# Expert weight chunks for gate and up: from halves of a pair to one expert's whole matrix

## The chip, the cores and the metric

The kernel runs on one core of one Trainium2 chip. The time is that of the device, in microseconds, for one launch: 785.94 us, the median of three runs. All numbers are float32.

## The reference

Two layers, each a mixer (linear attention heads and block attention over 256 tokens) followed by a mixture of experts. The change touches the experts alone. Each token goes to two of 16 experts, and each expert is a gated MLP:

```python
for e in range(MOE_N_EXPERTS):                       # 16
    he = jax.nn.silu(t @ w_g[e]) * (t @ w_u[e])      # t: 256 x 1024, w_g and w_u: 1024 x 512
    y = y + comb[:, e:e + 1] * (he @ w_d[e])         # w_d: 512 x 1024; comb is 0 for experts not chosen
```

`w_exp_gate` and `w_exp_up` are (2 layers, 16 experts, 1024, 512), `w_exp_down` is (2, 16, 512, 1024). One expert's matrix is 2 MiB, and a layer reads 16 x 3 of them, 100.7 MB.

## The kernel before

Each layer runs the mixer first and then the expert stage. In the expert stage the 16 experts are taken as eight pairs (0 to 7). The tokens of an expert are gathered into 64 slots; with the two experts of a pair side by side, TensorE's columns are used by both: expert e has rows `e * SLOTS` to `e * SLOTS + 63` of the PSUM bank, and the two matmuls of a step go to different halves of the array (`tile_position`). An input for which an expert had more than 64 tokens would make more rounds; here there is one round, and a layer has eight pairs.

**Chunks.** A pair's weights come in six chunks of 2 MiB (`EXPERT_CHUNKS`, line 83): 0 and 1 for gate, 2 and 3 for up, 4 and 5 for down. Each chunk is a half (the second number of the entry) of the contraction rows of both experts' matrices. In memory a matrix is laid out so that partition p has `KC` = 8 consecutive rows, 16 KB; a half of it is a run of 8 KB, and a chunk has 128 x 2 such runs. `expert_chunk` (line 417) gives the place of chunk j of pair parity k: even pairs use slots 0 to 3 of the ring, odd pairs use `att_buf` (three) and the end of `work` (one); chunks 4 and 5 have one place each, ring slots 4 and 5, for both parities (`EXTRA` = 4 chunks are doubled).

**The matmuls of a pair** (TensorE's `expert_pair`, line 921): gate and up at line 943, 2 kinds x 8 rows x 2 experts = 32 matmuls, each of which the trace shows as two instructions; the transposes of the hidden values at 953; the gather of the next pair's tokens at 895, in three places; and the down matmuls at 972, 16 matmuls for two chunks. Before a chunk's first matmul stands `expert_chunk_in(j)`, the wait for its landing. After a chunk's last matmul `m_free.by(last)` counts it as used. ScalarE's silu waits for the second such count of a pair, VectorE's product for the fourth, and ScalarE's copy of the result for the sixth (for the last pair for the first half of the last row group, `s_ldn`).

**The loads** are issued by SyncE in an order written out by hand (lines 442 to 539). During the mixer, as places come free: pair 0's six chunks and pair 1's chunks 0 to 3. In the expert stage `load_next` (506) waits for each `m_free` count in turn and issues the refill of that place: chunk j < 4 for two pairs later, chunks 4 and 5 for the next pair. For pairs 0 to 2 the order is 0 to 5, for pair 3 it is 0, 1, 4, 5, 2, 3, and for pairs 4 and 5 (`load_turn`) 4 and 5 come first. The last pair's chunk 5 is loaded in two pieces (538). SyncE issues in this order only: a wait holds all that stands behind it. GpSimd stores each pair's result rows to memory (`y_rows`), reads those of the first seven pairs back during the last pair, and VectorE adds them; the last pair's rows are scattered by TensorE at line 989 and added at 1627. The next layer's mixer weights (16 KB runs per partition, line 453) are issued after the read-back.

Of the kernel before, what the change touches and what calls it, by code (L numbers as in the profile page):

```python
# [35 lines left out]
P = 128  # L36
# [4 lines left out]
KC = D_MODEL // P  # L41
# [9 lines left out]
FF = 512  # L51
# [3 lines left out]
SLOTS = 64  # L55
# [27 lines left out]
EXPERT_CHUNKS = [("w_exp_gate", 0), ("w_exp_gate", 1), ("w_exp_up", 0), ("w_exp_up", 1), ("w_exp_down", 0), ("w_exp_down", 1)]  # L83
EXTRA = 4
# [111 lines left out]
def build(nc, a, out):  # L196
    with ExitStack() as ctx:
# [31 lines left out]
        banks = ctx.enter_context(nc.psum_tensor("banks", [P, 8, 512], F32))  # L229
# [47 lines left out]
        xg = view(work, 0, KC, P)  # L277
# [30 lines left out]
        def signal(name, per, ahead=0):  # L308
            return Signal(sem(name), per, ahead)
# [80 lines left out]
        m_xg = signal("gathered_copied", 2)  # L390
# [11 lines left out]
        m_free = signal("expert_chunks_used", RING, ahead=2 * RING)  # L402
# [9 lines left out]
        def slot_in(engine, l, j, loads, half, base):  # L412


            engine.wait_ge(s_slot[j], 16 * ((half if j < EXTRA else base) + ATT_LOADS[j] * l + loads))

        def expert_chunk(k, j, n):

            buf, start = ring, j * RING_ELEMS
            if k == 1 and j < EXTRA:  # L420
                buf, start = (att_buf, start) if j < EXTRA - 1 else (work, RT_END)
            return buf[:, start:start + RING_ELEMS].rearrange("p (e c n) -> p e c n", e=2, n=n)
# [20 lines left out]
        def _(sp):  # L443
# [4 lines left out]
            for l in range(DEPTH):  # L448
# [9 lines left out]
                def load_expert(pair, k, j):  # L458

                    name, hf = EXPERT_CHUNKS[j]  # L460
                    w = a[name][l][bass.ds((pair % PAIRS) * 2, 2)]
                    run = RING_ELEMS // 2
                    src = w.rearrange("e (p c) n -> p e (c n)", p=P)[:, :, hf * run:(hf + 1) * run]
                    dst = expert_chunk(k, j, run)[:, :, 0]
                    done = s_extra[j] if k == 1 and j < EXTRA else s_slot[j]
                    sp.dma_start(dst, src).then_inc(done, 16)

# [79 lines left out]
        def _(pe):  # L547
            mm = nc.tensor.matmul
# [198 lines left out]
            for l in range(DEPTH):  # L747
# [93 lines left out]
                for g in range(2):  # L841
                    for i in range(2):
                        for hh in range(2):
                            h = 4 * g + 2 * i + hh
                            last = weighted_values(4 + g, i, h, 0, st[:, h, :])
# [24 lines left out]
                for j in range(OUT_CHUNKS):  # L870
                    project_out(j, 0, moba_c)
                    last = project_out(j, 1, lin_c + moba_c)
# [48 lines left out]
                def expert_pair(q, k, last_pair=False, turn_next=False):  # L921

                    it = base + 2 * q + k

                    def expert_chunk_in(j):
                        if j >= EXTRA:
                            slot_in(pe, l + 1, j, q * 2 + k + 1, half, base)
                        elif k == 0:
                            slot_in(pe, l + 1, j, q + 1, half, base)
                        else:  # L930
                            pe.wait_ge(s_extra[j], 16 * (half + q + 1))

                    for kind, bank in ((0, 3), (1, 4)):
                        for j in (2 * kind, 2 * kind + 1):
                            if kind == 0:
                                pe.wait_ge(m_xg.sem, m_xg.at(it, j + 1))
                            expert_chunk_in(j)
                            w = expert_chunk(k, j, FF)
                            for c in range(4):
                                for e in range(2):  # L940
                                    r0 = e * SLOTS
                                    row = EXPERT_CHUNKS[j][1] * 4 + c
                                    last = mm(banks[r0:r0 + SLOTS, bank, :], xg[:, row, r0:r0 + SLOTS], w[:, e, c, :],  # L943
                                              start=j % 2 == 0 and c == 0, stop=j % 2 == 1 and c == 3,
                                              tile_position=(0, r0), skip_group_check=True)
                            m_free.by(last)

                    if not last_pair:
                        pe.wait_ge(m_sel.sem, m_sel.at(it, 2))
                        gather(1 - k, 0)  # L950
                    pe.wait_ge(m_h.sem, m_h.at(it, 1))
                    for c in range(FC):
                        last = nc.tensor.transpose(banks[:, 3, c * P:(c + 1) * P], hid[:, c, :], ident)  # L953
                    m_ht.by(last)
                    pe.wait_ge(s_tab.sem, s_tab.at(l, 1))
                    sum_rows(k)
                    if not last_pair:
                        if turn_next:
                            turn_selection(1 - k)
                        gather(1 - k, 1, range(2))  # L960
                    pe.wait_ge(m_htc.sem, m_htc.at(it, 1))
                    for j in (4, 5):
                        expert_chunk_in(j)
                        w = expert_chunk(k, j, D_MODEL)
                        for c in range(2):
                            if last_pair and j == 5 and c == 1:
                                pe.wait_ge(s_row3, 16 * (l + 1))
                            for nh in range(2):
                                for e in range(2):
                                    r0 = e * SLOTS  # L970
                                    row = EXPERT_CHUNKS[j][1] * 2 + c
                                    last = mm(banks[r0:r0 + SLOTS, 5 + nh, :], hid_t[:, row, r0:r0 + SLOTS],  # L972
                                              w[:, e, c, nh * 512:(nh + 1) * 512], start=row == 0, stop=row == FC - 1,
                                              tile_position=(0, r0), skip_group_check=True)
                                if last_pair and j == 5 and c == 1 and nh == 0:
                                    s_ldn.by(last)
                        m_free.by(last)
                    if not last_pair:
                        gather(1 - k, 1, range(2, 4))
                    if not last_pair:  # L980
                        return
                    pe.wait_ge(s_swc.sem, s_swc.at(l, 1))
                    for i in range(4):
                        t, nh = i // 2, i % 2
                        bank = (7, 2)[i % 2]
                        pe.wait_ge(m_yc.sem, m_yc.at(it, nh + 1))
                        if i >= 2:
                            pe.wait_ge(s_xadd.sem, s_xadd.at(l, i - 1))
                        s_z.by(mm(banks[:, bank, :], sel_t[:, t * P:(t + 1) * P], y_e[:, nh * 512:(nh + 1) * 512],  # L989
                                  start=True, stop=True))  # L990
# [719 lines left out]
```

## Time and profile before

| what | value |
|---|---|
| median of three runs | 785.94 us (784.94 to 789.98) |
| the profiled execution's own time | 787.37 us |
| its span, first to last instruction | 785.6 us |
| mean granted TensorE clock | 0.996 |
| TensorE matmul busy | 753.3 us (96%) |
| DMA on SyncE's queue | 29824 packets, 239.21 MB |

The profiled execution is one run; its span is 1.8 us shorter than its time, and its time is 1.4 us longer than the median. TensorE is named PE and its weight loads PEld, VectorE DVE, ScalarE ACT, GpSimd POOL, SyncE SP (SPq is its issuing). Busy time of matmuls is that of a pipelined engine. The expert stage of layer 0 runs from 180 to 393 us, that of layer 1 from 566 to 783 us.

### The profile page before, as it was taken

Reading aid. Unit: us, or ns where it says so; the run is one execution under the profiler, and the core shown is the slowest. Engines: PE = TensorE matmul, PEld = TensorE weight load, DVE = VectorE, ACT = ScalarE, POOL = GpSimd, SP = SyncE. Lnnn points to the kernel's source line nnn. Section 1 sums busy time; section 2 is a strip of 40 time slices with the busy share of each in tenths; the row PEclk is TensorE's granted clock in tenths of the full one; section 3 lists DMA queues with packets and bytes.
Section 4 is the critical chain, followed back from the end, with each engine's and each line's share of the span. In section 5 each row is a group of like instructions: output and inputs, shape, how many; then the busy total and the mean of one; then the engine's idle time right before and its main releaser. Section 6 shows DMA issues by size and latency. Waiting matters only on the chain.

```text
span 785.6 us, 12379 instructions
## 1 busy us (share of the span) xinstructions
PE 753.3 (96%) x5328; PEld 423.6 (54%) x5328; DVE 220.3 (28%) x529; ACT 200.6 (26%) x388; POOL 21.4 (3%) x30
## 2 busy tenths in 40 slices
PE   7999999989999999999799999999899999999996
PEld 6855865874444434443278466668644344434431
DVE  3157735032110101010330865531511010101003
ACT  4144357240110110011233342761401100100010
POOL 0001000000000000000000010000000000000010
PEclk9999999999999999999999999999999999999998
DMA  9937242966999999999896262257599999999994
GB/s 372 400 149 254 85 174 98 388 270 254 420 419 420 422 421 418 419 421 419 342 429 286 108 217 109 108 213 322 215 373 419 421 421 421 421 417 419 420 417 162
DMA packets 34555, 253.07 MB, mean 322 GB/s; under 512 B 3285, under 2 KB 3413, under 8 KB 8144
## 3 DMA queue, kind: packets, MB, share of 16 engines
q1 hardware_dynamic: 29824, 239.21, 74.3%
q0 software_dynamic: 4256, 12.04, 4.1%
q10 hardware_dynamic: 432, 1.19, 0.4%
q8 instruction: 33, 0.54, 0.3%
q14 instruction: 10, 0.08, 0.0%
HBM read 247.74 MB, written 12.58 MB: 331 GB/s over the span
## 4 chain that ended last, share of the span: by engine, by line
PE 77%; DMA 14%; DVE 4%; ACT 3%; issue 1%; SPq 0%; DVEq 0%
PE banks L943 21%; DMA ring<-in_w_exp_down_dram 12%; PE banks L972 12%; PE banks L580 12%; PE banks L572 9%; PE banks L710 7%; PE banks L895 7%; PE banks L630 2%; DMA ring<-in_mixer_weights_dram 1%; PE banks L989 1%; ACT att_buf L1168 1%; PE banks L731 1%; PE banks L953 1%; PE banks L690 1%; PE banks L652 1%
## 5 line engine op out<-in xcount | busy, mean ns | idle before, releaser
L972 PE MATMUL banks<-ring,work 128*64 128x512 f32 x512 | 116.5, 604 | 9.4 <-DMA ring<-in_w_exp_down_dram 8.5
L580 PE MATMUL banks<-ring,work 128*128 128x512 f32 (+2 forms) x320 | 114.2, 513 | 0.1
L943 PE MATMUL banks<-ring,work 128*64 128x512 f32 x512 | 111.6, 594 | 0.9 <-issue 0.9
L580 PEld LDWEIGHTS banks<-ring,work 128*128 128x128 f32 x320 | 60.0, 190 | 46.6 <-issue 42.1
L943 PE MATMUL banks<-att_buf,work 128*64 128x512 f32 x384 | 84.2, 594 | 0.0
L972 PEld LDWEIGHTS banks<-ring,work 128*64 128x64 f32 x512 | 35.1, 138 | 77.7 <-issue 62.2
L943 PEld LDWEIGHTS banks<-ring,work 128*64 128x64 f32 x512 | 36.3, 137 | 70.2 <-issue 69.5
L895 PEld LDWEIGHTS banks<-work,n_buf 128*128 128x128 f32 x512 | 60.7, 192 | 25.0 <-issue 22.7
L572 PE MATMUL banks<-work,ring 128*128 128x256 f32 x320 | 71.4, 380 | 2.1 <-DMA ring<-in_mixer_weights_dram 1.7
L895 PE MATMUL banks<-work,n_buf 128*128 128x128 f32 x512 | 68.9, 283 | 2.1 <-DVE work L1502 2.1
L1608 DVE TENSOR_TENSOR work<-work,banks 128x512 f32<-128x512 f32 x16 | 11.0, 687 | 199.0 <-PE banks L943 199.0
L572 PEld LDWEIGHTS banks<-work,ring 128*128 128x128 f32 x320 | 60.0, 190 | 10.8 <-issue 2.9
L1563 DVE TENSOR_TENSOR work<-banks,par_all 128x512 f32<-128x512 f32 x32 | 22.1, 691 | 145.0 <-PE banks L895 145.0
L710 PE MATMUL banks<-ring,n_buf 128*128 128x256 f32 x256 | 57.5, 382 | 0.0
L1240 ACT ACTIVATE work<-banks,small 128x512 f32<-128x512 f32 x32 | 20.4, 684 | 135.0 <-PE banks L972 134.9
L943 PEld LDWEIGHTS banks<-att_buf,work 128*64 128x64 f32 x384 | 26.8, 137 | 51.3 <-issue 50.3
L710 PEld LDWEIGHTS banks<-ring,n_buf 128*128 128x128 f32 x256 | 47.9, 190 | 6.8 <-issue 0.7
L1229 ACT ACTIVATE work<-banks 128x512 f32<-128x512 f32 x16 | 9.6, 597 | 137.0 <-PE banks L953 137.0
L1227 ACT ACTIVATE work<-banks 128x512 f32<-128x512 f32 x16 | 9.6, 597 | 101.2 <-PE banks L943 101.2
L1661 POOL DMA_INDIRECT y_rows<-work,slot_row x14 | 13.8, 987 | 575.3 <-ACT work L1240 575.3
L943 PE MATMUL banks<-work 128*64 128x512 f32 x128 | 28.9, 593 | 0.0
L1354 DVE TENSOR_TENSOR work<-att_buf,work 128x768 f32<-128x768 f32 x16 | 15.3, 956 | 31.7 <-ACT work L1087 31.7
(219 smaller groups left out, 607.8 us busy)
## 6 DMA issues: line engine op xcount, KB each, us to landing
ring<-in_w_exp_down_dram SPq DMA_DIRECT2D x30, 2048.0 KB, 16.0
ring<-in_mixer_weights_dram SPq DMA_DIRECT2D x16, 2048.0 KB, 13.6
ring<-in_w_exp_up_dram SPq DMA_DIRECT2D x16, 2048.0 KB, 17.4
att_buf<-in_w_exp_gate_dram SPq DMA_DIRECT2D x16, 2048.0 KB, 18.0
ring<-in_w_exp_gate_dram SPq DMA_DIRECT2D x16, 2048.0 KB, 14.6
att_buf<-in_w_exp_up_dram SPq DMA_DIRECT2D x8, 2048.0 KB, 19.0
work<-in_w_exp_up_dram SPq DMA_DIRECT2D x8, 2048.0 KB, 22.1
y_rows<-in_consts_dram POOLq DMA_DIRECT2D x8, 512.0 KB, 6.1
```

What stands on the lines that cost most here:

```text
L572: last = mm(banks[:, unit_bank[u], i * SEQ:(i + 1) * SEQ], w[:, c, f0 + i * P:f0 + (i + 1) * P], h_t[:, c, :], start=c == 0, stop=c == KC - 1)
L580: last = mm(banks[:, bank, i * n:(i + 1) * n], h_t[:, c, t * P:(t + 1) * P], w[:, c, f0:f0 + n], start=c == 0, stop=c == KC - 1)
L630: last = mm(banks[kb:kb + width, 4 + i, col:col + width], k_[r0:r1, f, t * P + kb:t * P + kb + width], q_[r0:r1, f, t * P + qb:t * P + qb ...
L710: last = mm(banks[:, wo_bank[j], t * OUT_COLS:(t + 1) * OUT_COLS], mix_t[:, c, t * P:(t + 1) * P], w[:, c, :], start=c == lin_c[0], stop=c ...
L895: last = mm(banks[:, hf, c * P:(c + 1) * P], xn[:, t, 4 * hf + c, :], sel[:, k, t, :], start=t == 0, stop=t == NT - 1)
L943: last = mm(banks[r0:r0 + SLOTS, bank, :], xg[:, row, r0:r0 + SLOTS], w[:, e, c, :], start=j % 2 == 0 and c == 0, stop=j % 2 == 1 and c == ...
L972: last = mm(banks[r0:r0 + SLOTS, 5 + nh, :], hid_t[:, row, r0:r0 + SLOTS], w[:, e, c, nh * 512:(nh + 1) * 512], start=row == 0, stop=row = ...
L1240: m_yc.by(fn(y_e[:, nh * 512:(nh + 1) * 512], banks[:, 5 + nh, :], ACT.Copy, scale=slot_w[:, k:k + 1]))
L1354: v.tensor_tensor(q_lvl[n % 2], qf, f, ALU.mult)
L1563: m_xg.by(v.tensor_tensor(xg[:, 4 * half:4 * half + 4, :], banks[:, half, :].rearrange("p (c s) -> p c s", c=4), bc(g, 4, P), ALU.mult))
L1608: m_h.by(v.tensor_tensor(hid, silu_g, banks[:, 4, :].rearrange("s (p c) -> s c p", c=FC), ALU.mult))
L1661: pool.indirect_dma_start(out=y_rows[:, :], out_offset=bass.IndirectOffsetOnAxis(ap=slot_row[:, k:k + 1], axis=0), in_=y_e, in_offset=None ...
```

## The change

Chunks 0 to 3 are now whole matrices: chunk 0 is the gate matrix of the pair's first expert, chunk 1 that of the second, chunks 2 and 3 the same for up. A chunk is then 128 runs of 16 KB. `hf`, which was the half, is the expert for these chunks. Chunks 4 and 5 are as they were. Sizes, places, the issue order and the number of DMAs stay.

In the matmuls the order is also as it was: over the eight rows c, and for each the two experts. As both matrices of a kind are used in every step, TensorE waits for both chunks ahead of the first step (before: for the second ahead of the fifth step), and the two `m_free` counts come with the last matmul of each expert, at c = 7 (before: after c = 3 and after c = 7). The wait for the second half of the gathered tokens stays ahead of the fifth step.

```diff
--- before.py
+++ after.py
@@ -460,8 +460,11 @@
                     name, hf = EXPERT_CHUNKS[j]
                     w = a[name][l][bass.ds((pair % PAIRS) * 2, 2)]
                     run = RING_ELEMS // 2
-                    src = w.rearrange("e (p c) n -> p e (c n)", p=P)[:, :, hf * run:(hf + 1) * run]
-                    dst = expert_chunk(k, j, run)[:, :, 0]
+                    src = w.rearrange("e (p c) n -> p e (c n)", p=P)
+                    if j < EXTRA:
+                        src, dst = src[:, hf], expert_chunk(k, j, run).rearrange("p e c n -> p (e c n)")
+                    else:
+                        src, dst = src[:, :, hf * run:(hf + 1) * run], expert_chunk(k, j, run)[:, :, 0]
                     done = s_extra[j] if k == 1 and j < EXTRA else s_slot[j]
                     sp.dma_start(dst, src).then_inc(done, 16)
 
@@ -931,19 +934,18 @@
                             pe.wait_ge(s_extra[j], 16 * (half + q + 1))
 
                     for kind, bank in ((0, 3), (1, 4)):
-                        for j in (2 * kind, 2 * kind + 1):
-                            if kind == 0:
-                                pe.wait_ge(m_xg.sem, m_xg.at(it, j + 1))
-                            expert_chunk_in(j)
-                            w = expert_chunk(k, j, FF)
-                            for c in range(4):
-                                for e in range(2):
-                                    r0 = e * SLOTS
-                                    row = EXPERT_CHUNKS[j][1] * 4 + c
-                                    last = mm(banks[r0:r0 + SLOTS, bank, :], xg[:, row, r0:r0 + SLOTS], w[:, e, c, :],
-                                              start=j % 2 == 0 and c == 0, stop=j % 2 == 1 and c == 3,
-                                              tile_position=(0, r0), skip_group_check=True)
-                            m_free.by(last)
+                        for e in range(2):
+                            expert_chunk_in(2 * kind + e)
+                        w = [expert_chunk(k, 2 * kind + e, FF).rearrange("p e c n -> p (e c) n") for e in range(2)]
+                        for c in range(KC):
+                            if kind == 0 and c % 4 == 0:
+                                pe.wait_ge(m_xg.sem, m_xg.at(it, c // 4 + 1))
+                            for e in range(2):
+                                r0 = e * SLOTS
+                                last = mm(banks[r0:r0 + SLOTS, bank, :], xg[:, c, r0:r0 + SLOTS], w[e][:, c, :],
+                                          start=c == 0, stop=c == KC - 1, tile_position=(0, r0), skip_group_check=True)
+                                if c == KC - 1:
+                                    m_free.by(last)
 
                     if not last_pair:
                         pe.wait_ge(m_sel.sem, m_sel.at(it, 2))
```

## Rows read from the trace of the kernel before

**Rows 1.** The page: TensorE's share of the span, and DMA engines in 40 slices.
```profile
PE 753.3 (96%) x5328; PEld 423.6 (54%) x5328; DVE 220.3 (28%) x529; ACT 200.6 (26%) x388; POOL 21.4 (3%) x30
...
DMA  9937242966999999999896262257599999999994
```

**Rows 2.** Chain that ended last, 180 to 285 us: start, length, what.
```profile
206.29 13.88 PE banks L943 x64
...
232.03 13.88 PE banks L943 x64
```

**Rows 3.** Stretches (from:to, length, busy by engine): before and in the expert stream.
```profile
core 0: us, PE busy (x) PEld busy (x) DVE busy (x) ACT busy (x) POOL busy (x), PEclk, DMA share, GB/s
...
179.00:184.00 5.00, 4.50 (x27) 2.07 (x27) 3.29 (x24) 1.28 (x1) 0.00 (x0) 1.00 0.02 5
187.00:371.00 184.00, 182.95 (x968) 80.14 (x966) 20.13 (x61) 20.64 (x32) 6.93 (x7) 1.00 1.01 420
```

**Rows 4.** Waits: TensorE for down chunks, us in total, times, longest.
```profile
PE banks L972 <- DMA ring<-in_w_exp_down_dram: 8.5, 6, 3.0
```

**Rows 5.** Timeline (start, length, [idle before]): the DMA waits and the scatters.
```profile
280.06 3.65 PE L972 MATMUL banks<-ring,work 128*64 128x512 f32 x16 [1.05 <-DMA ring<-in_w_exp_down_dram]
...
382.63 1.94 PE L972 MATMUL banks<-ring,work 128*64 128x512 f32 x8 [0.67 <-DMA ring<-in_w_exp_down_dram]
...
387.38 1.94 PE L972 MATMUL banks<-ring,work 128*64 128x512 f32 x8 [2.80 <-DMA ring<-in_w_exp_down_dram]
...
389.41 4.00 PE L989 MATMUL banks<-work 128*128 128x512 f32 x8
...
665.41 3.65 PE L972 MATMUL banks<-ring,work 128*64 128x512 f32 x16 [0.32 <-DMA ring<-in_w_exp_down_dram]
...
768.12 1.94 PE L972 MATMUL banks<-ring,work 128*64 128x512 f32 x8 [0.71 <-DMA ring<-in_w_exp_down_dram]
...
773.04 3.68 PE L972 MATMUL banks<-ring,work 128*64 128x512 f32 x8 [2.98 <-DMA ring<-in_w_exp_down_dram]
...
776.65 5.14 PE L989 MATMUL banks<-work 128*128 128x512 f32 x8
```

**Rows 6.** Timeline, SyncE's issues: the first two refills, and a single issue.
```profile
184.16 3.80 SPq L466 DMA_DIRECT2D ring<-in_w_exp_gate_dram  x2
...
357.74 0.37 SPq L466 DMA_DIRECT2D ring<-in_w_exp_down_dram  x1
```

**Rows 7.** Stretches, columns as in rows 3: expert chunks once, mixer chunks twice.
```profile
216.00:226.00 10.00, 10.00 (x62) 5.55 (x60) 1.83 (x6) 0.60 (x1) 0.00 (x0) 1.00 1.02 422
...
404.00:412.00 8.00, 8.00 (x38) 6.76 (x37) 2.38 (x6) 1.09 (x2) 0.00 (x0) 1.00 1.01 428
...
399.00:411.00 12.00, 11.56 (x53) 9.96 (x53) 2.38 (x6) 2.72 (x5) 0.00 (x0) 1.00 1.01 430
```

**Rows 8.** Instructions on the ring, 184 to 185 us: the first expert refill.
```profile
DMA to landing us min/median/max: 7.3/7.3/7.3
```

**Rows 9.** The same, 387 to 387.3 us: the first mixer chunk of layer 1.
```profile
DMA to landing us min/median/max: 7.4/7.4/7.4
```

**Rows 10.** The same, 389.5 to 390.6 us: three more mixer chunks.
```profile
DMA to landing us min/median/max: 18.5/23.0/27.4
```

**Rows 11.** Instructions on att_buf, 336.0 to 336.4 us: pair 7's gate chunks.
```profile
DMA to landing us min/median/max: 20.9/23.2/25.4
```

**Rows 12.** Instructions on work, 337.1 to 337.4 us: pair 7's chunk 3.
```profile
L466 SPq DMA_DIRECT2D work<-in_w_exp_up_dram x1: 469/469/469, 337.2 to 337.2; - x1
...
DMA to landing us min/median/max: 35.0/35.0/35.0
```

**Rows 13.** Timeline: pair 7's first three chunks, its fourth in layer 1, additions.
```profile
362.15 10.52 PE L943 MATMUL banks<-att_buf,work 128*64 128x512 f32 x48
...
390.62 1.48 DVE L1627 TENSOR_TENSOR x_buf<-x_buf,banks 128x512 f32<-128x512 f32 x2 [1.09 <-PE banks L989]
...
757.83 0.20 PEld L943 LDWEIGHTS banks<-work 128*64 128x64 f32 x4 [0.69 <-DMA work<-in_w_exp_up_dram]
```

**Rows 14.** Stretches, columns as in rows 3: the end of layer 1's down matmuls.
```profile
773.00:776.70 3.70, 3.66 (x9) 0.82 (x9) 2.32 (x2) 0.69 (x1) 0.00 (x0) 0.50 0.00 0
```

## The prediction

> **What bounds the kernel.** I read the page first, then the list of waits, then the chain that ended last, the order of time around each DMA wait, and last the stretches by DMA rate. TensorE is busy for 96% of the span, so it looks like the only limit; but the slices show the DMA engines at nine tenths in two long stretches, the two expert stages [rows 1]. Both are nearly the limit there. One pair of experts keeps TensorE for 25.75 us: the gate and up matmuls begin at 206.29 and again at 232.03 [rows 2]. The same pair needs six chunks of 2 MiB, 12.58 MB, and at 420 GB/s [rows 3] that is 30.0 us. So TensorE lives on what was loaded ahead and the queue catches up with it. In the list of waits TensorE stands 8.5 us for down chunks, six times [rows 4]. Put in order of time these are the same three places in each layer: the second down chunk of pair 3 (1.05 and 0.32 us), then both down chunks of pair 7, which is the last (0.67 and 2.80; 0.71 and 2.98) [rows 5]. Those six make up the 8.5.
>
> The decisive question is whether the queue ever runs dry in an expert stage. From 187 to 371 us the DMA share is 1.01 at 420 GB/s, while from 179 to 184 it is 0.02 [rows 3]; layer 1 repeats this. So the stream starts with the first refill of the stage, issued at 184.16 [rows 6], and runs without a hole until the last down piece lands. Whatever delays that first refill delays everything behind it, and whatever makes a chunk shorter is summed over the chunks.
>
> **What the change does, part by part.**
>
> The matmuls: their number, shapes and order are the same. Both versions go through the eight rows of the contraction and alternate the two experts; only the place of the weights differs. Cost nothing. Waits ahead of them: the same number.
>
> The size of the runs. Gate and up chunks go from 256 runs of 8 KB to 128 of 16 KB. The trace of before has both: the mixer's weights are loaded in 16 KB runs, and with several of them queued they move at 428 to 430 GB/s, expert chunks at 422 in an undisturbed stretch [rows 7] and 420 over the whole stream with its row stores [rows 3]; I take 428.5 and 421.5. A chunk of 2.097 MB takes 2.097/0.4215 = 4.975 us against 2.097/0.4285 = 4.894, so 0.08 us less. The landings agree: the last three mixer chunks of layer 1, issued from 389.6 to 390.5, land after 18.5, 23.0 and 27.4 us, the first at 408.1 and the last at 417.9, so 4.9 apart [rows 10]. Of the chunks in the stream, the gate and up chunks of pairs 2 to 7 gain, 24 a layer: 24 x 0.08 = 1.95 us at the end of the stream. The first place that waits, pair 3's down chunk, has the 12 of pairs 2 to 4 ahead of it: 0.96 us. What is loaded before 180 us (pairs 0 and 1) lands with time to spare and gains nothing. Bounds of the gain per chunk: 0, and 0.12, from the highest rate of any mixer stretch, 430, against the mean of the expert stream, 420 [rows 3, 7].
>
> The Trainium skill (DMA: Bandwidth & Descriptors, Why small descriptors are slow) charges a fixed three beats of 32 bytes per packet. By that an 8 KB run costs 259 beats for 256 and a 16 KB run 515 for 512; as an estimate from this page the chunk is 0.6% or 0.03 us shorter, 0.7 us a layer, and the whole sum would be about 4.6 us instead of 2.1. The rates of this trace differ by 1.6%, and I take those.
>
> The frees. Chunk 0 was freed after the first half of the gate matmuls, chunk 2 after the first half of the up matmuls. Now both are used to the end of their kind: chunk 0 is free one matmul before chunk 1. The old issues stand at 184.16 and 187.59 (the timeline merges the two into 3.80 us, and a single issue takes 0.37, so they are 3.43 apart) [rows 6], and one of the 32 matmuls of gate and up takes 13.88/32 = 0.43 us [rows 2]. The new first issue is therefore at 187.59 - 0.43 = 187.16, 3.0 us late. As the DMA engines are idle at that point, the stream starts 3.0 us late. A first refill of the long kind has the same lead: the mixer's first chunk, issued at 387.1 as the queue runs empty, lands after 7.4 us, the first expert refill after 7.3 [rows 8, 9]. Bounds: 2.7 (two experts' matmuls overlap and e = 0 ends earlier) and 3.4. The later frees, chunk 2 of pair 0 and chunks 0 and 2 of each pair after, are 3.0 us late too, but fall under a queue that holds more: the stream's new first chunk lands at 187.16 + 7.4 = 194.6 and the second 4.9 later at 199.5, and chunk 2 is issued between, at 194.0; in pair 1 chunk 0 is issued at about 206.29 + 7.0 - 0.4 = 212.9, when six chunks, worth 5 x 4.9 us after 194.6, last until about 219; from pair 4 on SyncE waits for down chunks first, in the code's order, and the gate chunks are free long before. These cost nothing as long as the DMA share stays at 1.
>
> The wait ahead of a kind. Both chunks of a kind must now be there before its first matmul, 3.5 us earlier for the second. That costs something where the second lands late. Pair 7's chunk 3 is issued at 337.20 and lands after 35.0 us, at 372.2 [rows 12]; the matmuls of the three chunks before it end at 362.15 + 10.52 = 372.7, and in layer 1 the weight loads waited 0.69 us for it, until 757.83 [rows 13]. Elsewhere the margin is wide, except pair 7's chunk 1 (issued at 336.18, landed after 25.4 us at 361.6 [rows 11]; needed from 362.15 + 2.04 = 364.2 on, and then there at about 362.8).
>
> **The sum.** In layer 0, pair 3's chunk 5 lands 3.0 - 0.96 = 2.04 us later, at 282.1; TensorE was ready at 279.0, so its work moves by 2.04 us from there. Pair 7's chunk 3 lands at 372.2 + 1.05 = 373.2. The up matmuls would start at 362.15 + 7.0 (two thirds of 10.52) + 2.04 = 371.2 and wait 2.0 us. They end at 373.2 + 7.0 = 380.2, 4.1 later than before (362.15 + 13.95 = 376.1 [rows 2, 13]). Chunk 4's matmuls move from 378.31 (the 382.63 of the next less 0.67 and 3.65 [rows 5]) to 382.4, and with 3.65 and 1.94 us the first half of chunk 5 ends at 388.0, and its last piece lands at 387.33 + 1.05 = 388.4, where TensorE took it up at 387.38. So the end of the layer moves by 1.05 us: most of the new stall takes the place of the old 2.80, and the DMA decides. In layer 1 the same sum gives the up matmuls at 757.8 + 1.05 = 758.9 and the last piece at 773.04 + 1.05 = 774.1, where chunk 5's first half is done at 773.8; again 1.05. The rows of the earlier pairs are read back from memory in the same microseconds and share the queue's end; VectorE has added them 1.09 us before the scatter's first addition at 390.62 [rows 13], so they stay covered. Total 2 x (3.0 - 1.95) = 2.1 us. Against the profiled execution's own 787.37 (span 785.6) that is 789.5. This execution lies 1.43 above the median of 785.94, so I forecast **788.0**.
>
> **The clock.** In layer 1 the granted clock is 0.50 from 773.0 to 776.7 [rows 14], the lower of the two levels (1.2 GHz), after TensorE had stood 2.98 us; the last eight matmuls then take 3.68 us where layer 0's take 1.94 [rows 5]. Together with the slower scatter after it (5.14 against 4.00 us [rows 5]) that is 2.9 us. In layer 0 a stand of 2.80 brought no such fall. In the new order the idle time before the last piece is about 0.4 us, and the stall stands before the up matmuls, where lost speed is mostly hidden by the wait for the last piece. The fall may be gone; how many of the unprofiled runs have it now is not known (their lowest, 784.94, is 2.4 below the profiled time), so I leave it out of the forecast and keep 2.9 us downward.
>
> **Rivals.**
> A, the clock stays up at the end: 788.0 - 2.9 = 785.1. For it: the smaller idle time. Against: the new stalls of about 2 us.
> B, runs of 16 KB gain nothing here: the mixer's rows lie far apart in memory, an expert's matrix is one block, and the 421 GB/s may be what this stream gives. Then 3.0 a layer: 785.94 + 6.0 = 791.9.
> C, on the slower side beyond 1%: the whole-matrix chunk streams slower than the halves. It decides from (3.93 - 3.0)/24 = 0.04 us more per chunk, a rate of 418 instead of 421.5. No row of before speaks for it; at 0.1 us more per chunk it is 785.94 + 2 x 5.4 = 796.7.
> D, the late start does not count because the queue has holes that absorb it, and only the rate is left: 785.94 - 3.9 = 782.0. Against it: the share of 1.01 over 184 us.
> E, faster beyond 1%: the six waits all go, 8.5 us, to 777.4. It needs the last piece 4.3 us earlier in each layer in spite of the late start, (4.3 + 3.0)/24 = 0.30 us a chunk, a rate of 449 GB/s; no stretch shows more than 430.
>
> **How the numbers follow.** Forecast 0.50, A 0.20, B 0.10, C 0.07, D 0.09, E 0.04. The range from 783.5 to 792.5 leaves out C, D and E, 0.20; its upper end is B with the clock term's remainder, its lower end A with 0.12 us a chunk (1.9 less), rounded. The likeliest one's own range is 786 to 790. A measurement of this kernel can tell about 1%, 7.9 us, from no change: faster than 778.1 is E, 0.04; slower than 793.8 is C, 0.07, and a little of B with a second clock fall, 0.01; within 1% 0.88.
>
> **What would show it.** Right: gate and up loads in 128 packets at 428 GB/s; the first refill of each layer issued near 187.2 instead of 184.16; pair 3's second down chunk taken up near 282; a wait of about 2 us before pair 7's up matmuls that was not there; the last piece of down at about 388.4. Wrong: a hole in the DMA share between the first refill and the end, an unchanged rate, or down chunks (still 8 KB) that become slower beside the long runs.

## The result and the profile after

The changed kernel takes 789.59 us, the median of 20 runs (788.04 to 791.50); the kernel before, on the same chips, 787.07 (783.96 to 790.41, 20 runs). The ratio is 1.0036 with a 95% interval of 1.0023 to 1.0049, so 1.8 to 3.9 us slower, about 2.8. The forecast was 2.1 us slower, and 788.0; it was counted from the first median of 785.94, and the kernel before has 787.07 here, so of the 1.6 us between 788.0 and 789.59 1.1 is the starting point. In a later comparison of 12 against 24 runs the same kernel gave 1.0026 (1.0006 to 1.0047). The profiled execution has a span of 786.8 us against 785.6.

The page of the changed kernel: TensorE's share, the DMA slices and SyncE's queue (number of packets, MB, share of the engines).

```profile
PE 752.7 (96%) x5328; PEld 425.9 (54%) x5328; DVE 220.3 (28%) x529; ACT 200.7 (26%) x388; POOL 21.4 (3%) x30
...
DMA  9937242964999999999897362257569999999995
...
q1 hardware_dynamic: 21632, 239.21, 73.7%
```

The queue moves the same bytes in 8192 packets fewer: 64 chunks of gate and up, 128 packets less each. The tenth slice, in which the stream of layer 0 starts, reads 4 where it read 6 [rows 1]: the engines begin later.

The waits of the changed kernel, by what ended them (total, times, longest). The down waits went from 8.5 us, six times [rows 4], to 5.4, three times, and the costliest groups show a new one before the up matmuls:

```profile
PE banks L974 <- DMA ring<-in_w_exp_down_dram: 5.4, 3, 2.2
...
L945 PE MATMUL banks<-att_buf,work 128*64 128x512 f32 x384 | 112.0, 594 | 4.3 <-DMA work<-in_w_exp_up_dram 4.3
```

The expert stage does not begin at the same time in every execution. So that executions can be compared, times are counted below from its first gate matmul. In the kernel before that is at 180.47 us in layer 0 and 566.55 in layer 1 (chain that ended last: start, length, what):

```profile
180.47 13.95 PE banks L943 x64
...
566.55 13.95 PE banks L943 x64
```

In order of time, the changed kernel (start, length, [idle before]):

```profile
180.53 3.65 PE L945 MATMUL banks<-ring,work 128*64 128x512 f32 x16 [0.60 <-issue]
...
187.63 0.80 SPq L469 DMA_DIRECT2D ring<-in_w_exp_gate_dram  x2
...
277.69 3.65 PE L974 MATMUL banks<-ring,work 128*64 128x512 f32 x16 [2.21 <-DMA ring<-in_w_exp_down_dram]
...
282.68 3.65 PE L974 MATMUL banks<-ring,work 128*64 128x512 f32 x16 [1.33 <-DMA ring<-in_w_exp_down_dram]
...
373.99 0.61 PE L945 MATMUL banks<-att_buf,work 128*64 128x512 f32 x1 [2.14 <-DMA work<-in_w_exp_up_dram]
...
374.44 0.59 PE L945 MATMUL banks<-att_buf,work 128*64 128x512 f32 x1
...
374.48 0.59 PE L945 MATMUL banks<-work 128*64 128x512 f32 x1
...
383.29 7.09 PE L974 MATMUL banks<-ring,work 128*64 128x512 f32 x32 [0.42 <-ACT work L1231]
...
390.47 4.01 PE L991 MATMUL banks<-work 128*128 128x512 f32 x8
...
665.86 8.71 PE L974 MATMUL banks<-ring,work 128*64 128x512 f32 x32 [1.83 <-DMA ring<-in_w_exp_down_dram]
```

Read against [rows 5, 6]: the first refill is at 187.63 where it was at 184.16, from the stage's first matmul 7.10 us against 3.69, so 3.41 late. Pair 3's second down chunk is taken up at 282.68 where it was 280.06. Ahead of it there is a wait of 2.21 us for pair 3's first down chunk (1.83 in layer 1), which the kernel before does not have. The wait of 2.14 us before pair 7's up matmuls is new too. The last pair's down matmuls then run from 383.29 without a stop of their own, and the scatter begins at 390.47 instead of 389.41. Counted from the stage's first matmul, the layer's end has moved by 1.00 us.

The end of the same layer on VectorE, and layer 1's end on TensorE:

```profile
389.17 1.23 DVE L1621 TENSOR_TENSOR x_buf<-x_buf,ring 128x1024 f32<-128x1024 f32 x1 [1.29 <-DMA ring<-y_rows]
390.43 1.23 DVE L1622 TENSOR_TENSOR x_buf<-x_buf,ring 128x1024 f32<-128x1024 f32 x1
391.69 0.69 DVE L1629 TENSOR_TENSOR x_buf<-x_buf,banks 128x512 f32<-128x512 f32 x1
...
778.80 1.96 PE L991 MATMUL banks<-work 128*128 128x512 f32 x4
781.09 1.95 PE L991 MATMUL banks<-work 128*128 128x512 f32 x4 [0.34 <-DVE x_buf L1629]
```

The 1.09 us between VectorE's last addition of read-back rows and the scatter's first addition [rows 13] are gone: the addition at 390.43 ends at 391.66 and L1629 starts at 391.69. In layer 0 this costs nothing yet, in layer 1 the scatter stands 0.34 us for it.

Stretches of the changed kernel (columns as in [rows 3]): the stream, two with a low clock, and the place where the clock had been low before.

```profile
190.00:371.00 181.00, 177.47 (x942) 78.35 (x940) 20.15 (x61) 19.47 (x30) 6.93 (x7) 1.00 1.01 424
563.40:566.70 3.30, 3.30 (x19) 3.30 (x17) 0.34 (x1) 0.00 (x0) 0.00 (x0) 0.50 0.49 211
665.80:669.10 3.30, 3.24 (x8) 1.01 (x10) 0.00 (x0) 0.00 (x0) 0.00 (x0) 0.50 1.08 449
773.00:776.70 3.70, 3.70 (x20) 1.18 (x18) 2.45 (x2) 0.00 (x0) 0.00 (x0) 1.00 0.73 291
```

The stream still has no hole (share 1.01) and moves 424 GB/s where it moved 420 [rows 3]. The low clock of the end [rows 14] is gone from this execution. Two others are there: one on the gather before layer 1's experts, ahead of anything the change touches in that layer, and one in the first half of pair 3's down matmuls, behind the new stall of 1.83 us there. The stall in the same place in layer 0, 2.21 us, has no fall behind it.

### The profile page after: what moved, and what is told of

Its sections match the earlier page's. It is cut to its first block, busy times and chain, and to the rows that moved or that the text cites. A ratio compares the mean times of both kernels' runs of the same rounds, so it can differ in the third digit from the quotient of the medians.

```text
span 786.8 us, 12387 instructions
## 1 busy us (share of the span) xinstructions
PE 752.7 (96%) x5328; PEld 425.9 (54%) x5328; DVE 220.3 (28%) x529; ACT 200.7 (26%) x388; POOL 21.4 (3%) x30
## 4 chain that ended last, share of the span: by engine, by line
PE 75%; DMA 15%; DVE 5%; ACT 3%; issue 1%; SPq 0%; POOL 0%; POOLq 0%; DVEq 0%; ACTq 0%
PE banks L945 20%; PE banks L974 12%; PE banks L583 12%; PE banks L575 9%; PE banks L713 7%; PE banks L898 7%; DMA ring<-in_w_exp_down_dram 6%; DMA work<-in_w_exp_up_dram 4%; PE banks L633 2%; DMA ring<-y_rows 2%; DMA ring<-in_mixer_weights_dram 1%; DMA y_rows<-work,slot_row 1%; ACT att_buf L1170 1%; PE banks L734 1%; PE banks L991 1%
## 5 line engine op out<-in xcount | busy, mean ns | idle before, releaser
L945 PE MATMUL banks<-att_buf,work 128*64 128x512 f32 x384 | 112.0, 594 | 4.3 <-DMA work<-in_w_exp_up_dram 4.3
L945 PEld LDWEIGHTS banks<-att_buf,work 128*64 128x64 f32 x384 | 35.0, 137 | 73.6 <-issue 72.6
L945 PE MATMUL banks<-work 128*64 128x512 f32 x128 | 56.3, 593 | 0.0
```

The costliest lines, as they stand in the source:

```text
L945: last = mm(banks[r0:r0 + SLOTS, bank, :], xg[:, c, r0:r0 + SLOTS], w[e][:, c, :], start=c == 0, stop=c == KC - 1, tile_position=(0, r0), ...
```

## The experiments

Each ratio is against runs of the kernel before in the same comparison.

**Late frees alone.** The kernel before, with both counts of a kind at its last row; 8 KB runs and old waits.

```diff
+                                    if j % 2 == 1 and c == 3:
+                                        m_free.by(last)
-                            m_free.by(last)
```

> The kernel before with one part of the change: both counts of a kind's chunks come at its last row, so chunk 0 and chunk 2 are freed late; runs stay 8 KB, waits stay where they were. Theory (the load stream has no hole, so its start sets its end): first refill of layer 0 at about 187.6 instead of 184.16, pair 3's second down chunk taken up near 283.4 instead of 280.06, the last piece near 390.8 instead of 387.38; 3.4 us a layer, 6.8 us in all, ratio about 1.0087. Rival (holes in the stream take up a late start): the first refill is late, the last piece is not, ratio 1.000.

Measured: 793.19 us, ratio 1.0088 (1.0067 to 1.0109). Its timeline:

```profile
180.22 4.08 PE L943 MATMUL banks<-ring,work 128*64 128x512 f32 x18 [0.50 <-issue]
...
187.33 0.88 SPq L466 DMA_DIRECT2D ring<-in_w_exp_gate_dram  x2
...
283.26 0.34 PEld L973 LDWEIGHTS banks<-ring,work 128*64 128x64 f32 x4 [0.52 <-DMA ring<-in_w_exp_down_dram]
...
390.58 2.42 PE L973 MATMUL banks<-ring,work 128*64 128x512 f32 x8 [2.97 <-DMA ring<-in_w_exp_down_dram]
```

From the stage's first matmul the refill comes after 7.11 us instead of 3.69, and the last piece is taken up after 210.36 instead of 206.91: 3.42 us in, 3.45 out. In layer 1 it is 3.23 out (782.05 less 572.33, against 773.04 less 566.55). The delay passes through 200 us of stream with little or no loss. Holes that take up a late start (rival D) are refuted.

**Late frees of pair 0 alone.** TensorE's loop is unrolled by one turn, and only pair 0 of each layer frees late.

```diff
+                                    if late and j % 2 == 1 and c == 3:
+                                        m_free.by(last)
+                            if not late:
+                                m_free.by(last)
...
+                expert_pair(0, 0, late=True)
+                expert_pair(0, 1)
+                with pe.Fori(1, inner) as q:
```

> The kernel before, where only pair 0 of each layer gives its chunks 0 and 2 back late (both counts at the last row); pairs 1 to 7 free early, runs are 8 KB, waits are old. Theory (the first refill starts the stream, every later free falls under a queue that holds more): the same loss as with all frees late, ratio 1.0088 against before, within 1.007 to 1.011; last piece of layer 0 near 390.5. Rival (late frees of the other pairs share in the loss): clearly less, the first refill alone 1.004 or below.

Measured: 792.91 us, ratio 1.0071 (1.0044 to 1.0097). The point is just inside the expected band, and the rival's bound of 1.004 lies outside the interval. The interval overlaps that of the run before, and by the medians alone the other pairs' late frees could still add 0.2%. The traces speak against it; this is layer 1:

```profile
571.37 1.94 PE L943 MATMUL banks<-ring,work 128*64 128x512 f32 x8
...
781.26 1.94 PE L975 MATMUL banks<-ring,work 128*64 128x512 f32 x8 [2.80 <-DMA ring<-in_w_exp_down_dram]
```

The last piece is taken up 209.89 us after the stage's first matmul, 3.40 later than before (206.49), where all frees late gave 3.23; in layer 0 it is 3.99 against 3.45, with a stream of 416 GB/s instead of 420. With the first refill alone late the end is at least as late as with all frees late, so in these two executions, one of each kernel, the other pairs' late frees add nothing.

**Early waits alone.** The kernel before, with both waits of a kind ahead of its first matmul.

```diff
+                            if j == 2 * kind:
+                                expert_chunk_in(j)
+                                expert_chunk_in(j + 1)
-                            expert_chunk_in(j)
```

> The kernel before with one part of the change: TensorE waits for both chunks of a kind ahead of its first matmul; frees, runs and addresses as before. Theory: only pair 7's up matmuls stand, until the fourth chunk lands at about 372.2, some 3 us; they end at 379.2 instead of 376.1, and the last piece of down at 387.33 still decides, so the layer's end does not move, ratio 1.000. Rival (the wait itself is what costs): the 3 us stall comes through in both layers, 6 us, ratio 1.0076.

Measured: 789.09 us, ratio 1.0033 (1.0017 to 1.0049). Neither expectation. Its timeline, and the stretches at the two stalls:

```profile
375.66 5.35 PE L945 MATMUL banks<-att_buf,work 128*64 128x512 f32 x16 [3.10 <-DMA work<-in_w_exp_up_dram]
380.81 3.63 PE L945 MATMUL banks<-work 128*64 128x512 f32 x16
...
762.55 6.61 PE L945 MATMUL banks<-att_buf,work 128*64 128x512 f32 x16 [3.18 <-DMA work<-in_w_exp_up_dram]
```

```profile
376.10:379.40 3.30, 3.30 (x10) 1.19 (x8) 0.00 (x0) 0.00 (x0) 1.10 (x2) 0.50 1.00 411
761.80:768.40 6.60, 5.84 (x14) 1.91 (x16) 0.00 (x0) 0.00 (x0) 1.51 (x2) 0.50 1.01 413
```

The stalls are of the expected size (3.1 us), but the clock falls to 0.50 behind or within both. Half of the up matmuls then take 5.35 and 6.61 us where the other half take 3.63, so TensorE's chain passes the last down piece as the bound. By the expectation's numbers there was 0.3 us of room: 378.31 + 3.10 + 3.65 + 1.94 = 387.0 [rows 5] against 387.33.

**Early waits, the stall filled.** The same kernel with three matmuls in the stall whose result nobody reads (fillers).

```diff
+                                if last_pair and kind == 1:
+                                    keep_busy(0, 2 * SEQ, steady, 3)
```

> The kernel with early waits only, which came out 0.33% slower than before, plus three idle-time matmuls of 512 columns (about 0.85 us each) ahead of the last pair's up wait, written to a bank nobody reads. Theory: the 3.1 us stall there costs through the clock, since the granted clock was 0.50 right after it in both layers (376.0 to 379.4 and 761.7 to 768.5) and half of the up matmuls took 5.35 and 6.61 us instead of 3.6; with the engine kept at work the clock stays at 1.00 there, the last down piece decides again, ratio 0.998 to 1.000. Rival (the stall itself lengthens the chain, the clock is chance): still 1.003. Rival (the filler delays the up matmuls): above 1.003.

Measured: 785.80 us, ratio 0.9998 (0.9982 to 1.0014). More work, and by the two ratios 0.35% less time. Its timeline:

```profile
371.71 3.65 PE L947 MATMUL banks<-att_buf,work 128*64 128x512 f32 x16 [0.28 <-DMA work<-in_w_exp_up_dram]
...
386.82 1.94 PE L976 MATMUL banks<-ring,work 128*64 128x512 f32 x8 [0.45 <-DMA ring<-in_w_exp_down_dram]
```

The other executions say the same as the two profiled ones. The mean granted clock lies between 0.986 and 0.991 in all 12 executions with early waits, between 0.995 and 1.000 in all 12 with the stall filled, and between 0.991 and 1.000 in the kernel before beside either. With the engine at work the wait itself costs nothing, as the first theory had it; the price of the early waits was the clock.

**Long runs alone.** Gate and up are laid out so that a half of a pair is one block with 16 KB per partition; halves, frees and waits stay as before.

```diff
+    w = w.reshape(DEPTH, PAIRS, 2, P, 2, RING_ELEMS // 2).transpose(0, 1, 4, 3, 2, 5)
+    return w.reshape(DEPTH, PAIRS * 2 * P, RING_ELEMS)
...
+                        src = a[name][l][bass.ds((pair % PAIRS) * (2 * P) + hf * P, P)]
+                        dst = expert_chunk(k, j, run).rearrange("p e c n -> p (e c n)")
```

> The kernel before, with gate and up laid out in memory so that a half of a pair is one block of 128 rows of 16 KB: long runs alone, with the old halves, frees and waits. Theory: first refill at 184.16 as before, every gate and up chunk 0.08 to 0.12 us shorter, last piece of layer 0 at 385.4 to 384.5 instead of 387.33, 2 to 3 us a layer, ratio 0.995 to 0.992. Rival (run length has no price in this stream): ratio 1.000. Rival (the three-beat price of a page, 0.03 us a chunk): 1.4 us in all, ratio 0.998.

Measured: 781.09 us, ratio 0.9940 (0.9920 to 0.9959). Its timeline, and the stream:

```profile
183.98 3.76 SPq L476 DMA_DIRECT2D ring<-in_w_exp_gate_dram  x2
...
384.21 1.94 PE L982 MATMUL banks<-ring,work 128*64 128x512 f32 x8 [1.64 <-DMA ring<-in_w_exp_down_dram]
...
385.30 1.23 DVE L1629 TENSOR_TENSOR x_buf<-x_buf,ring 128x1024 f32<-128x1024 f32 x1 [1.17 <-DMA ring<-y_rows]
```

```profile
187.00:371.00 184.00, 183.89 (x972) 80.44 (x970) 20.14 (x61) 20.67 (x32) 6.93 (x7) 1.00 1.01 424
```

The last piece is taken up at 384.21, where it was 387.38 [rows 5]; counted from the stage's first matmul (180.29 here) that is 3.0 us sooner. But the read-back, which used to end with it (387.04 by VectorE's next addition), now ends last, at 385.3. So what the queues load for the stage ends about 1.9 us sooner, 0.08 us a chunk; that the rest of the 3.0 is the order of the two at the end is likely and not shown. The single packets agree: by the trace an 8 KB packet takes 313 ns on its engine and a 16 KB one 612 (medians), so two short ones take 14 ns more than a long one. The packed chunk is also one block of memory, which a halved one is not. That this is the cause is unlikely: the mixer's 16 KB packets, whose rows lie far apart, take 611 ns in the kernel before. The price of nothing (rival B) is refuted: the gain is 4.7 us, 3.2 to 6.3 by the interval. The Trainium skill (DMA: Bandwidth & Descriptors, Why small descriptors are slow) gives a fixed overhead of about three cycles per packet. The estimate worked out from it, 1.4 us in all, lies outside the interval too.

**Pair 0 in halves.** The changed kernel, but pair 0 of each layer keeps halves and old frees.

```diff
-                load_expert(0, 0, 3)
+                load_half(0, 0, 3)
...
+                expert_pair(0, 0, halves=True)
+                expert_pair(0, 1)
+                with pe.Fori(1, inner) as q:
```

> The changed kernel, but pair 0 of each layer keeps halves of 8 KB runs with the early frees and the old waits; pairs 1 to 7 are as changed. Theory: all the loss of the change is the late first refill of each layer, so with the first refill back at 184.2 only the shorter chunks are left: last piece of layer 0 at about 385, ratio to the kernel before 0.995 (about 4 us faster), to the changed kernel about 0.991. Rival (the loss is in the waits or in later frees of pairs 1 to 7): no better than the changed kernel, ratio 1.003. TensorE's program grows by one unrolled turn, which may cost some tenths of a us.

Measured: 781.27 us, ratio 0.9935 (0.9915 to 0.9956). Its timeline:

```profile
183.89 3.76 SPq L476 DMA_DIRECT2D ring<-in_w_exp_gate_dram  x2
...
386.83 3.99 PE L1013 MATMUL banks<-work 128*128 128x512 f32 x8
```

One pair of eight in the old form turns 0.36% slower into 0.65% faster, with nothing laid out anew in memory. The scatter begins at 386.83 where the changed kernel's begins at 390.47; from the stage's first matmul (180.21 here) it is 3.32 us sooner, and the refill 3.42, so nearly the whole delay is back. This version beats both kernels.

**The same with the stall filled.** Two filler matmuls ahead of the last pair's up wait, as above.

> The changed kernel with pair 0 in halves (0.9935 of before), plus two filler matmuls of 512 columns (1.7 us) in the 2.5 us stall ahead of the last pair's up matmuls. Theory: the stall of 2.5 us is followed by a lower clock in some executions only (none in the profiled one), so the median gains at most 1 us: ratio 0.992 to 0.9935. Rival (the fillers push the up matmuls): above 0.9945.

Measured: 781.69 us, ratio 0.9935 (0.9912 to 0.9958). No gain: the stall there (2.52 us in layer 0, 2.42 in layer 1) brings no loss that the median shows, and in the profile of the unfilled kernel no fall stands behind either.

**The changed kernel with the stall filled, and once more unchanged.**

> The changed kernel with two filler matmuls of 512 columns (1.7 us) in the 2.1 us stall ahead of the last pair's up matmuls. Theory: the clock falls behind this stall in some executions (the unprofiled ones show mean clocks of 0.988 to 0.998), so the filler takes about 1 us off the median, ratio to before 1.002 to 1.003; the late first refill stays. Rival (the stall is the loss): near 1.000. Rival (the clock plays no part): 1.0036 unchanged.

> The changed kernel itself, once more beside the other two on the same chip: ratio 1.0023 to 1.0049 as before. If it is outside, the comparison between calls is worth less than the intervals say.

Measured: 789.25 us, 1.0024 (1.0006 to 1.0042), against 789.63 us, 1.0026 (1.0006 to 1.0047), for the unchanged one beside it. A filler in the 2.1 us stall gains nothing that can be measured, where one in the 3.1 us stall gained 0.33%. So the clock behind this stall is no large part of the loss of the change. The expectation of 1.002 to 1.003 was met, but so was the unfilled kernel's 1.0026, so it decides nothing for its theory.

**All three parts without whole matrices.** Blocks as above, late frees, early waits.

> The kernel before with halves packed as blocks of 16 KB rows, and with the late frees and the early waits of the change: all that the change does to run length, frees and waits, but half matrices of two experts in a chunk and not one expert's whole. Theory (these three parts are all of the change): the same as the changed kernel, ratio 1.0036, first refill near 187.6, last piece near 387.8. Rival (which matrix a chunk reads matters by itself, as addresses in memory): a ratio outside 1.0023 to 1.0049.

Measured: 790.12 us, ratio 1.0049 (1.0031 to 1.0067). The intervals of this and of the changed kernel overlap over most of their length, though the point lies at the edge of the band. Its stall before pair 7's up matmuls is 2.10 us in layer 0 (2.14 there). In layer 1 it is 2.60, and the clock is at 0.50 from 762.2 to 765.6: half of the up matmuls take 5.10 us. The kernel before also had the clock higher in this comparison (median of the runs' means 0.997) than beside the repeated changed kernel (0.993), which raises this ratio; the times themselves are 790.12 and 789.63. Which expert a chunk belongs to has no effect that shows; the two intervals leave room for a few tenths of a per cent at most.

**Down packed too.** Gate, up and down in blocks, halves and frees as before.

> The kernel before with gate, up and down packed in pair-halves of 128 rows of 16 KB: early frees, old waits, 13 more long chunks in each layer's stream. Packed gate and up alone gave 0.994, and TensorE still stood 1.64 us before the last piece of layer 0 (384.21). Theory: 13 x 0.09 = 1.2 us a layer more, last piece near 383.0, ratio about 0.991. Rival (TensorE's own chain is reached first, or the read-back of the earlier rows ends last): no better than 0.994.

Measured: 780.83 us, ratio 0.9934 (0.9911 to 0.9958), no better than gate and up alone. Its timeline tells why:

```profile
381.92 1.22 DVE L1629 TENSOR_TENSOR x_buf<-x_buf,ring 128x1024 f32<-128x1024 f32 x1 [4.91 <-DMA ring<-y_rows]
...
386.94 1.28 DVE L1637 TENSOR_TENSOR x_buf<-x_buf,banks 128x512 f32<-128x512 f32 x2
...
387.77 1.96 PE L999 MATMUL banks<-work 128*128 128x512 f32 x4 [1.77 <-DVE x_buf L1637]
```

The stream moves 426 GB/s and no down wait is left, but the scatter's second half stands 1.77 us for VectorE. VectorE waits for the first read-back until 381.92, and its four additions then run until 386.9. The rival was right: the read-back, with the additions behind it, ends last.

## Why the prediction was right, and where its terms were off

**The bound.** Right. The stream has no hole before or after, and a late first refill comes out at the end of the layer almost in full (3.42 us in, 3.45 and 3.23 out).

**Long runs.** The term was 0.08 us a chunk, 1.95 a layer. The end of the loads in the packed kernel gives 0.08 and 1.9. In the changed kernel pair 3's second down chunk is taken up 2.56 us later from the stage's first matmul (282.68 less 180.53, against 280.06 less 180.47), behind a refill 3.41 late. So the 12 long chunks ahead of it gave 0.85, 0.07 each (0.96 forecast). The whole stream's rate rose from 420 to 424. Right, and it was read from the mixer's chunks in the same trace. The three beats per packet of the Trainium skill (DMA: Bandwidth & Descriptors, Why small descriptors are slow), by the prediction's estimate 0.03 us a chunk, do not agree with the measurement.

**The late first refill.** The mechanism held; the term was mis-sized. "Chunk 0 is free one matmul before chunk 1", 3.0 us late, became 3.41: SyncE's two issues take 0.80 us together, about its own time for two, so both chunks come free together. The 0.43 us of a matmul was an average over two that run side by side: the two experts' matmuls of a step start 0.04 us apart (374.44 and 374.48), on different halves of the array. 3.41 is just beyond the upper bound of the text, 3.4; its lower bound, 2.7, went the wrong way.

**Pair 3.** The prediction looked only at the second down chunk and had it land at 282.1, with TensorE ready at 279.0. In fact the first one already came late. In the kernel before it was issued at 253.3, landed after 21.7 us, at 275.0, and was needed at 275.36: 0.4 us of room. Behind a refill 3.41 us late it cost a wait of 2.21 us (1.83 in layer 1) that no step of the prediction has. The sum did not suffer by it, as the second chunk sets when TensorE goes on: 282.68, 0.6 us after the forecast, and the wait before pair 7's up matmuls hides that. What it costs through the clock is open.

**The wait ahead of a kind.** Forecast 2.0 us before pair 7's up matmuls, measured 2.14 and 2.18. The sum had it hidden behind the last piece; that failed, as the next paragraph shows: TensorE's chain, which this wait is part of, was the later of the two. What the sum did not hold is that such a stall can lower the clock behind it; in the profiled executions it did in both layers at 3.1 us, which cost 0.33%, and in neither at 2.1 us, where filling it gained nothing that can be measured.

**The end of the layer.** Forecast +1.05 us with the last down piece deciding; measured +1.00 in layer 0, but not by that road, so the agreement is in part luck. The last piece landed at 387.8 (388.4 forecast), a microsecond before it was needed, and TensorE's chain from the late up matmuls (383.29 + 7.09 = 390.4) decided, with the read-back just behind it. The step "they stay covered", for the read-back rows, failed: the 1.09 us of room was used up, and in layer 1 the scatter stood 0.34 us for it. The read-back is issued only when pair 6's rows are stored, so it moved with TensorE and not with the queue: issued at 375.68 instead of 372.36, taken up at 389.17 instead of 387.04.

**The sum.** The parts measured alone are +0.88% (late frees), -0.60% (long runs) and +0.33% (early waits); they add to +0.61%, and the change gives +0.36%. The difference lies within the intervals of the three; the stall of the early waits, which shrinks from 3.1 to 2.1 us when TensorE already arrives late, works the same way. 2.1 us was forecast for the median, and 2.5 by the medians or 2.8 by the ratio was measured; the 0.41 us a layer by which the refill was mis-sized would bring the forecast to 2.9.

**The clock.** Rival A said that the fall at the end of layer 1 goes. In the profiled execution it did, but two others appeared, and the median did not follow. In the unprofiled runs the mean granted clock lies between 0.988 and 0.998 after and between 0.988 and 1.000 before. The eight lowest times of the kernel before in these comparisons (783.70 to 784.45 us) all have a clock of 0.999 or 1.000, so much of the spread between executions of one kernel goes with the clock. When it falls is open. Behind pair 3's new stall it fell in one of the two layers in five of the six profiled kernels with a late refill (in one layer of the changed kernel, behind 1.83 us and not behind 2.21), and whether a part of the 2.8 us is due to that no run tells.

## What to carry to other kernels

Where the engines' queue never runs dry, look for the instant that starts the stream: a microsecond lost there is a microsecond at the end, while later delays of the same kind vanished here. Before a chunk's shape is changed for longer runs, ask when its place comes free; only the first pair had to keep the old shape here. And a wait that seems covered can cost through the clock: compare the stall with a version in which the engine is kept at work.

## What the runs showed of the hardware that was not expected

A stall of 3.1 us of TensorE was followed by a granted clock of 0.50 in both layers (the stretches at 376 and 762 us above), and the mean clock was 0.991 or less in all 12 executions; three matmuls that do nothing useful removed it and took 0.35% off the kernel. The length of the stall alone doesn't tell whether the clock falls. It stayed up behind 3.07 us before the last piece (first refill alone late, layer 0), behind 2.96 (all frees late, layer 1) and behind 2.80 (kernel before, layer 0), and it fell at 2.98 (kernel before, layer 1) and at 2.01 (gate and up packed, layer 1: the eight matmuls then take 3.43 us instead of 1.94).

GpSimd's row stores slow down beside long runs. From issue to landing (min/median/max of 14) they take, in the kernel before, the changed kernel and the one with everything packed:

```profile
DMA to landing us min/median/max: 8.1/8.3/9.2
```

```profile
DMA to landing us min/median/max: 8.1/9.0/10.7
```

```profile
DMA to landing us min/median/max: 10.3/10.4/11.1
```

With 8 KB runs and late frees the median stays at 8.3, and with only gate and up packed it is 8.7, so it goes with the runs' length and not with the later frees. As the read-back waits for these stores, the longer runs push back the transfer that then ends last: from pair 6's last store to the read-back's issue it is 9.0 us in the kernel before (363.37 to 372.36) and 11.1 with everything packed (361.93 to 373.06).
